# Attention steps regrouped by query head: both key-value heads in one step, and an output kept feature-major

## The edit

A step is now one query head of each key-value head. The two score matmuls of a step read the two halves of the partitions (row groups) and write two PSUM banks; the values are the stationary operand of 64 columns, the transposed exponentials are streamed, and the two heads write the two column halves, so that the outcome stands feature-major. The four transposes of a block's outcome are gone; instead VectorE spreads the reciprocal softmax sums over 512 columns (`divisors_spread`), TensorE turns that tile with four transposes (`divisors_turned`), ScalarE copies the undivided outcome out of PSUM (`before_division`) and VectorE multiplies (`normed`). The exponentials' transposes use one PSUM bank instead of two. The scan of the delta rule gives up one bank, and its matmuls run in three groups, separated by waits, instead of two. The divided blocks 0 and 1 are split later, in step 13 on ScalarE and step 14 on VectorE. Not shown: the convolution's taps count on one semaphore instead of two, and the rotary angles' on another one.

```diff
@@ -344,16 +344,18 @@
         ZERO = unit(18)
         QT = [side(unit(19 + c // 2), c % 2) for c in range(4)]
         KT, VT = side(unit(21), 0), side(unit(21), 1)
-        ON = side(unit(21), 1)
+        YU = [side(unit(a), b) for a, b in ((18, 0), (18, 1), (2, 0), (2, 1))]
         UT, CY, ZT = unit(22), unit(23), unit(24)
         ROTT = side(unit(25), 0)
+        RDEN = [side(unit(25), 0), side(unit(0), 0)]
         VTOK = side(unit(25), 1).rearrange("p (n d) -> p n d", n=4)
         R8, LN8, G8, Z8, T8, X8 = (side(unit(n), a)[0:8] for n, a in ((24, 0), (24, 1), (25, 0), (25, 1), (23, 0), (22, 0)))
         ROWS = C("rows")
         colb = small[:, 0:16].rearrange("p (m h) -> p m h", m=4)
         cole = small[:, 16:64].rearrange("p (m k h) -> p m k h", m=4, k=3)
         egl = small[:, 64:80]
-        mx, negm, rsum, esk, rden = ([small[:, 80 + 16 * n + 8 * a:88 + 16 * n + 8 * a] for a in range(2)] for n in range(5))
+        mx, negm, rsum, esk = ([small[:, 80 + 16 * n + 8 * a:88 + 16 * n + 8 * a] for a in range(2)] for n in range(4))
+        rden = [small[:, 144 + 8 * n:152 + 8 * n] for n in range(2)] + [small[:, 168 + 8 * n:176 + 8 * n] for n in range(2)]
         nsink = small[:, 160:168]
         STEPS = 16
 
...
@@ -383,6 +385,8 @@
         I_FILL = I_DZ
         FILL_BANK = (4, 6)
         OUT_BANK = (0, 1, 3, 4, 0, 1, 0, 1)
+        SCORE_BANKS = ((0, 1), (3, 5))
+        DIVISOR_BANK = (7, 6, 7, 5)
 
         block = ctx.enter_context(nc.Block())
 
...
@@ -808,20 +811,32 @@
                         pe.wait_ge(sem("r_ready"), v)
                     else:
                         pe.wait_ge(sem("state_ready"), 7 * layer + n)
-                    for k in range(2 if n else 1):
-                        if k:
-                            pe.wait_ge(sem("scan_begun"), 6 * layer + n)
-                        for hp in range(2):
-                            for par in range(2):
-                                u = (2 * par + hp) * 4 + n // 2
-                                pr = slice(64 * par, 64 * par + 64)
-                                o = ps[pr, 5 + 2 * hp, 256 + n % 2 * 64:320 + n % 2 * 64]
-                                if k == 0:
-                                    ins = pe.matmul(o, KGAT[cr, u, 0:64], UW[cr, u, 0:64], start=True, stop=(n == 0))
-                                else:
-                                    ins = pe.matmul(o, cmp(NP)[pr, hp * 8 + n % 2 * 4 + n // 2, :], ST[pr, n - 1, hp, :],
-                                                    start=False, stop=True)
-                        ins.then_inc(sem("scan_begun" if n and k == 0 else "scan_done"), 1)
+
+                    def of_chunk(hp, start, stop):
+
+                        for par in range(2):
+                            u, pr, at = (2 * par + hp) * 4 + n // 2, slice(64 * par, 64 * par + 64), 256 + hp * 128 + n % 2 * 64
+                            ins = pe.matmul(ps[pr, 7, at:at + 64], KGAT[cr, u, 0:64], UW[cr, u, 0:64], start=start, stop=stop)
+                        return ins
+
+                    def of_state(hp, start, stop):
+
+                        for par in range(2):
+                            pr, at = slice(64 * par, 64 * par + 64), 256 + hp * 128 + n % 2 * 64
+                            ins = pe.matmul(ps[pr, 7, at:at + 64], cmp(NP)[pr, hp * 8 + n % 2 * 4 + n // 2, :],
+                                            ST[pr, n - 1, hp, :], start=start, stop=stop)
+                        return ins
+
+                    if n == 0:
+                        of_chunk(0, True, True)
+                        of_chunk(1, True, True).then_inc(sem("scan_done"), 1)
+                    else:
+                        of_chunk(0, True, False).then_inc(sem("scan_begun"), 1)
+                        pe.wait_ge(sem("scan_begun"), 12 * layer + 2 * n - 1)
+                        of_state(0, False, True)
+                        of_state(1, True, False).then_inc(sem("scan_begun"), 1)
+                        pe.wait_ge(sem("scan_begun"), 12 * layer + 2 * n)
+                        of_chunk(1, False, True).then_inc(sem("scan_done"), 1)
 
                 def outputs():
 
...
@@ -913,56 +928,61 @@
 
                 def scores(i):
 
-                    n, r, b = i // 4, slice(64 * (i // 2 % 2), 64 * (i // 2 % 2) + 64), i % 2
+                    n, c = i // 4, i % 4
                     lo = P if n == 0 else 0
                     if i >= 2:
                         pe.wait_ge(sem("mx_ready"), STEPS * layer + i - 1)
-                    else:
-                        pe.wait_ge(sem("roped"), 5 * layer + 3 + 2 * b)
-                        pe.wait_ge(sem(f"bank_free{b}"), U_IN[layer] + 8)
-                    for c in range(2):
-                        ins = pe.matmul(ps[:, b, c * 256 + lo:c * 256 + 256], QT[2 * b + c][r, n * P:(n + 1) * P],
+                    if i < 4:
+                        pe.wait_ge(sem("roped"), 5 * layer + 2 + c)
+                    if i == 0:
+                        for b in range(2):
+                            pe.wait_ge(sem(f"bank_free{b}"), U_IN[layer] + 8)
+                    for a in range(2):
+                        r = slice(64 * a, 64 * a + 64)
+                        ins = pe.matmul(ps[:, SCORE_BANKS[i % 2][a], lo:256], QT[c][r, n * P:(n + 1) * P],
                                         KT[r, (n - 1) * P + lo:(n + 1) * P], start=True, stop=True)
                     ins.then_inc(sem("scores_done"), 1)
 
                 def probs_turned(i):
 
-                    n, b = i // 4, i % 2
                     pe.wait_ge(sem("exp_ready"), STEPS * layer + i + 1)
-                    if i >= 2:
-                        pe.wait_ge(sem("pt_ready"), STEPS * layer + i - 1)
-                    for c in range(2):
-                        for kb in range(1 if n == 0 else 0, 2):
-                            ins = pe.transpose(ps[:, 2 + b, c * 256 + kb * P:c * 256 + kb * P + P],
-                                               EX[i % 4][:, c, kb * P:(kb + 1) * P], C("ident"))
+                    if i:
+                        pe.wait_ge(sem("pt_ready"), STEPS * layer + i)
+                    for a in range(2):
+                        for kb in range(1 if i < 4 else 0, 2):
+                            ins = pe.transpose(ps[:, 2, a * 256 + kb * P:a * 256 + kb * P + P],
+                                               EX[i % 4][:, a, kb * P:(kb + 1) * P], C("ident"))
                     ins.then_inc(sem("pt_done"), 1)
 
                 def attend(i):
 
-                    n, a, b = i // 4, i // 2 % 2, i % 2
+                    n, c = i // 4, i % 4
                     first = 1 if n == 0 else 0
                     pe.wait_ge(sem("pt_ready"), STEPS * layer + i + 1)
                     if i == 0:
                         pe.wait_ge(sem("bank_free0"), U_IN[layer] + 9)
-                    elif i % 4 == 0:
-                        pe.wait_ge(sem("on_ready"), 4 * layer + n)
-                    for c in range(2):
-                        at = (2 * b + c) * P + a * 64
-                        for kb in range(first, 2):
-                            ins = pe.matmul(ps[:, 4, at:at + 64], PT[i % 4][:, c, kb, :],
-                                            VTOK[:, n - 1 + kb, 64 * a:64 * a + 64], start=(kb == first), stop=(kb == 1))
+                    elif c == 0:
+                        pe.wait_ge(sem("pv_copied"), 4 * layer + n)
+                    for kb in range(first, 2):
+                        for a in range(2):
+                            ins = pe.matmul(ps[64 * a:64 * a + 64, 4, c * P:(c + 1) * P],
+                                            VTOK[:, n - 1 + kb, 64 * a:64 * a + 64], PT[i % 4][:, a, kb, :],
+                                            start=(kb == first), stop=(kb == 1))
                     ins.then_inc(sem("pv_done"), 1)
 
-                def out_turned(n):
-
-                    pe.wait_ge(sem("on_ready"), 4 * layer + n + 1)
-                    if n:
-                        pe.wait_ge(sem("ylo_ready"), LO_OF[layer][n - 1])
+                def divisors_turned(n):
+
+                    pe.wait_ge(sem("rden_ready"), 4 * layer + n + 1)
+                    if n < 2:
+                        pe.wait_ge(sem("osq_ready"), 2 * v)
+                    elif n == 2:
+                        pe.wait_ge(sem("on_ready"), 4 * layer + 1)
                     else:
-                        pe.wait_ge(sem("state_ready"), 7 * v)
+                        pe.wait_ge(sem("mx_ready"), STEPS * v)
                     for c in range(4):
-                        ins = pe.transpose(ps[:, 5, c * P:(c + 1) * P], ON[:, c * P:(c + 1) * P], C("ident"))
-                    ins.then_inc(sem("ot_done"), 1)
+                        ins = pe.transpose(ps[:, DIVISOR_BANK[n], c * P:(c + 1) * P], RDEN[n % 2][:, c * P:(c + 1) * P],
+                                           C("ident"))
+                    ins.then_inc(sem("rden_turned"), 1)
 
                 def conv_sum(src, waited, done):
 
...
```

(131 more changed lines are left out.)

## The program it belongs to

```python
def swa_attention(q, k, v, sinks):          # q: 8 heads of 64 features, k and v: 2 heads; window and block of 128
    ...
    kb, vb = band(k), band(v)               # for each block of 128 queries, the 256 keys before and in it
    s = jnp.einsum('bnqhgd,bnkhd->bnhgqk', qb, kb, preferred_element_type=jnp.float32) * (HEAD_DIM ** -0.5)
    ...
    s = jnp.where(valid[None, :, None, None], s, -jnp.inf)
    sink = sinks.astype(jnp.float32).reshape(1, 1, ATTN_HKV, ATTN_GROUP, 1, 1)
    m = jnp.maximum(jnp.max(s, axis=-1, keepdims=True), sink)
    p = jnp.exp(s - m)
    p = p / (jnp.sum(p, axis=-1, keepdims=True) + jnp.exp(sink - m))
    o = jnp.einsum('bnhgqk,bnkhd->bnqhgd', p.astype(v.dtype), vb)
    return o.reshape(B, S, ATTN_QW)
...
def token_mixer(h, cos, sin, w_in, ...):
    proj = h @ w_in                         # columns for three parallel branches
    ...
    y_attn = swa_attention(q, k, v, sinks)
    ...
    o = gated_delta_rule(qd, kd, vd, g, beta)         # y_dn: chunks of 64 tokens, a state carried from chunk to chunk
    ...
    u = causal_dwconv(u, cv_dw_w) + cv_dw_b           # y_cv: 31 taps, then layer norm and SiLU
    ...
    return jnp.concatenate([y_attn, y_dn, y_cv], axis=-1) @ w_out
...
    for l in range(DEPTH):                  # 2 layers: mixer, then a dense SwiGLU (layer 0) or 8 experts, top 2 (layer 1)
        ...
```

## Where the time went without the edit

| what | before |
|---|---|
| time, median of 3 runs | 1624.18 us (1619.82 to 1624.78) |
| span of the profiled execution, first to last instruction | 1611.0 us |
| TensorE busy, share of the span | 95% |
| VectorE busy | 73% |
| ScalarE busy | 50% |
| chain that ended last, TensorE's share | 89% |
| mean granted TensorE clock, as a share of full speed | 0.978 |

### Its profile

How to read it: one execution, slowest core, us unless ns; L and a number is a source line. 1 busy time by engine, 2 the same in 40 slices (tenths; PEclk the granted TensorE clock), 3 DMA queues, 4 the chain that set the end, 5 groups by cost and what they waited for, 6 DMA issues and landing times.

```text
span 1611.0 us, 22425 instructions
## 1 busy us (share of the span) xinstructions
PE 1532.8 (95%) x8920; PEld 1211.2 (75%) x8920; DVE 1177.3 (73%) x1453; ACT 804.1 (50%) x937; POOL 59.8 (4%) x49
## 2 busy tenths in 40 slices
PE   6899999989999999998999999699999999999993
PEld 6567877768888888885678768488888888888883
DVE  6777876766666665446578765579999999998994
ACT  2554236442222232224542364577777777777774
POOL 8200000000000000000000000010000000000001
PEclk9999999999999999999999999899999999999996
DMA  8362311436555564531211003499999999999975
GB/s 343 105 234 81 93 53 53 157 131 196 180 177 181 182 193 147 181 106 53 66 47 51 24 28 108 192 365 407 386 390 397 390 389 386 384 389 396 393 272 169
DMA packets 94744, 341.37 MB, mean 212 GB/s; under 512 B 10033, under 2 KB 14129, under 8 KB 91953
## 3 DMA queue, kind: packets, MB, share of 16 engines
q1 hardware_dynamic: 92336, 331.56, 56.7%
q0 software_dynamic: 2304, 8.39, 1.4%
HBM read 317.89 MB, written 22.02 MB: 211 GB/s over the span
## 4 chain that ended last, share of the span: by engine, by line
PE 89%; DVE 4%; ACT 3%; DMA 2%; issue 1%; POOL 0%; SPq 0%; POOLq 0%; ACTq 0%; DVEq 0%
PE ps L623 34%; PE ps L1194 10%; PE ps L1192 10%; PE ps L1193 10%; PE ps L924 2%; DMA scr<-in_ada 2%; DVE scr L1663 2%; PE ps L952 1%; PE ps L781 1%; PE ps L773 1%; PE ps L936 1%; PE ps L636 1%; PE ps L1034 1%; PE ps L594 1%; PE ps L1036 1%
## 5 line engine op out<-in xcount | busy, mean ns | idle before, releaser
L1660 DVE TENSOR_TENSOR wlm<-rawm,hlo 128x2048 fp32r<-128x2048 f32 x120 | 274.7, 2290 | 26.4 <-ACT hlo L1289 24.7
L1233 ACT ACTIVATE whi<-raw 128x1024 fp32r<-128x1024 f32 (+1 forms) x114 | 125.4, 1102 | 316.5 <-PE ps L623 273.0
L1289 ACT ACTIVATE hlo<-rawm 128x2048 fp32r<-128x2048 f32 x120 | 230.0, 1918 | 77.9 <-PE ps L1194 77.9
L623 PE MATMUL ps<-hhi,whi 128*128 128x512 f32 x624 | 255.2, 409 | 2.4 <-ACT sg L1532 2.4
L1670 DVE TENSOR_TENSOR wlo<-raw,whi 128x1024 fp32r<-128x1024 f32 (+1 forms) x114 | 147.1, 1291 | 146.7 <-ACT whi L1233 144.6
L623 PE MATMUL ps<-hhi,wlo 128*128 128x512 f32 x624 | 249.0, 399 | 0.0
L623 PE MATMUL ps<-hlo,whi 128*128 128x512 f32 x624 | 247.7, 397 | 0.0
L1193 PE MATMUL ps<-wlm,xgh 128*128 128x512 f32 x480 | 188.0, 392 | 0.0
L1660 DVE TENSOR_TENSOR wlm<-rawm,whm 128x2048 fp32r<-128x2048 f32 x60 | 137.6, 2293 | 27.9 <-ACT whm L1289 27.8
L623 PEld LDWEIGHTS ps<-hhi,whi 128*128 128x128 f32 x624 | 118.2, 189 | 42.0 <-issue 12.7
L1192 PE MATMUL ps<-hlo,xgh 128*128 128x512 f32 x360 | 143.8, 399 | 0.6 <-issue 0.6
(11 more groups left out here) (330 smaller groups left out, 2564.5 us busy)
## 6 DMA issues: line engine op xcount, KB each, us to landing
rawm<-in_wm SPq DMA_DIRECT2D x360, 512.0 KB, 7.4
raw<-in_w SPq DMA_DIRECT2D x98, 512.0 KB, 3.6
adah<-in_ada SPq DMA_DIRECT2D x56, 512.0 KB, 4.4
scr<-in_ada SPq DMA_DIRECT2D x20, 1024.0 KB, 6.3
raw<-in_w SPq DMA_DIRECT2D x16, 704.0 KB, 4.2
xs<-scr SPq DMA_DIRECT2D x15, 512.0 KB, 5.5
ys<-yb SPq DMA_DIRECT2D x15, 512.0 KB, 8.5
xg<-xs SPq DMA_DIRECT2D x14, 512.0 KB, 7.0
```

The costliest lines, as they stand in the source:

```text
L623: ins = pe.matmul(ps[:, b, :], a, r[:, k0 + k, :], start=(start and first and k == ks[0] and n == 0), stop=(stop and last and k == ks[-1] ...
L1233: act.activation(whi[:, slot, 0:width], raw[:, slot, 0:width], ACT.Copy).then_inc(sem("hi_ready"), 1)
L1289: act.activation(hi_pair(q), raw_pair(q), ACT.Copy).then_inc(sem("him_ready"), 1)
L1660: return dve.tensor_tensor(out, a, b, op)
```

## Forecast, written ahead of the run

TensorE was to bound the attention until the delta rule's outputs end, VectorE behind them. The terms -4.8 + 4 + 1 to 1.5 gave about +0.5 us a layer, +1 us in all: 1625 us, range 1614 to 1632.

## On the chip

Change in run time: +0.59%.

| what | before | changed |
|---|---|---|
| median of 15 runs each | 1619.82 us (1614.77 to 1624.85) | 1627.99 us (1625.60 to 1632.68) |
| ratio to before, 95% interval | | 1.0059 (1.0044 to 1.0075) |
| span of the profiled execution | 1611.0 us | 1625.9 us |
| mean granted TensorE clock | 0.978 | 0.968 |

The change is slower by 0.59%.

What follows compares the result with a forecast made beforehand.

Steps and rivals of the forecast that it cites:

- The place: Attention: TensorE alone sets the pace until the delta rule's outputs end; behind them VectorE, held at the second spreading.
- The gain ahead of the outputs: Before the delta rule's outputs end, where TensorE sets the pace: about 4.8 us a layer gained.
- The scores: Attention steps on TensorE: score matmuls fall by about 0.5 us a step, from 1.06 us.
- the values: Attention steps on TensorE: value matmuls fall by about 0.34 us a step, from 0.84 us.
- a step of the delta rule's scan: Delta rule's scan: the extra wait costs about 0.2 us in each of six steps.
- Two tiles in different halves of the array: TensorE: tiles in different halves overlap, as four half-width tiles in the scan take 0.40 us, little more than one latency.
- The loss behind the outputs: Behind the delta rule's outputs, VectorE's list: the convolution's sum comes about 4 us later after the outputs than before.
- The tail: Last step: sums, spreading, transposes and values in a row, with two blocks split first; 1 to 1.5 us a layer more.
- VectorE's splits of two blocks: Last step: VectorE splits two blocks first, part of the tail's about 1 us more.
- The sum: Whole attention: -4.8 + 4 + 1 to 1.5 is about +0.5 us a layer, +1 us in all.
- the likeliest case, no change: Whole kernel: time within 0.3% of before, chance 0.47.
- The strongest case against it: VectorE keeps pace with shorter TensorE steps, half of 10 us a layer stays, ending at 1614 us; chance of faster 0.28.

## Looking back

### Why the prediction was right on the place and wrong on the size

The main cause: a copy that waits for ScalarE stands in the middle of VectorE's list, and the work behind it waits too. It is the second spreading of divisors, which copies a block's reciprocal softmax sums over 512 columns. VectorE stood idle for 8.27 us ahead of it, and the time from the end of the delta rule's outputs to the convolution's first sum rose from 19.1 to 26.1 us in layer 0. With this spreading moved from step 8 to step 10, and nothing else, the kernel took 1616.9 us instead of 1628.0, 0.9995 (0.9975 to 1.0015) of the time before the change. The same wait put alone into the kernel before, without any of the regrouping, made it slower by 1.06% (0.76 to 1.36).

The prediction added up a gain ahead of the outputs' end, a loss behind it and a longer tail (from the convolution's first sum to the output projection).

- **The place was right.** It was said that TensorE sets the pace up to the end of the delta rule's outputs, that VectorE takes over behind it, and that the second spreading waits for ScalarE's copy and holds back the maxima and taps behind it. The trace shows VectorE idle for 8.27 us at that copy and its work behind the outputs risen from 13.5 to 17.9 us.
- **The gain ahead of the outputs was 2.9 us a layer, not 4.8.** The scores fell by 0.43 us a step and not by 0.5, the values by 0.25 and not by 0.34, and a step of the delta rule's scan rose by 0.29 us and not by 0.2. Two tiles in different halves of the array were taken to cost little more than one. The Trainium skill, page "TensorEngine Tiling (Array Packing)", section "Theoretical Speedup", gives up to 2 times for a dimension of 64 or less; this trace shows 1.7 times for the scores (1.06 to 0.63 us) and 1.4 times for the values (0.84 to 0.59 us, with the operands exchanged).
- **The loss behind the outputs was 7.0 us a layer, not 4.** This is the step that failed most. VectorE's list was counted, but the sum had no term for TensorE's clock in the chain behind the outputs. Idle for up to 3.05 us at a time and then working at half clock (1.2 of 2.4 GHz), it took 3.29 us for the convolution's sum instead of 1.79, and 3.44 us instead of 1.77 for the delta rule's. The granted clock of the stretch fell from 1.00 to 0.80. The Trainium skill, page "TensorE: Matmul & The Clock Gate", section "Part 1: The HAM clock gate", says that half speed is the default state and that activity releases it; the fall in this stretch, where TensorE was idle for 5.4 of 26.1 us, agrees with that; a projection granted 0.86 right behind 12.84 busy us of 13.40, told below, does not. With TensorE's idle stretches filled with extra matmuls the stretch was 25.1 us instead of 26.1, and the filling matmuls themselves held up the chain by about 1.3 us; so about 2.3 us of the 7.0 are the clock's, an estimate from the chains of waits of the two kernels. The 4.7 us that are left for VectorE's list and its wait are close to the 4 that were forecast.
- **The tail grew by 2.8 us in layer 0 and 2.2 us in layer 1, not by 1 to 1.5.** The forecast had VectorE's splits of two blocks into a high and a low part ahead of the last maxima and the last block's divisors in a row. The splits are worth 1.2 us by the trace of the run in which they were moved. The clock was left out here too: the last transposes and values ran at half clock and the second sum in part (2.10 us against 1.82), and with TensorE's idle stretches filled the tail of layer 0 was 1.4 us shorter.
- **The sum** was forecast as about +0.5 us a layer. With the measured terms it is -2.9 + 7.0 + 2.8 = +6.9 us in layer 0 and -2.9 + 6.9 + 2.2 = +6.2 us in layer 1, in two single profiles; the medians are 8.2 us apart. The range of 1614 to 1632 us held the 1628.0 us; the likeliest case, no change, did not come. That 1625 lies only 3 us from 1628.0 is in part luck: it was counted from the 1624.18 us of three runs, and the median of fifteen runs of the kernel before is 1619.82 us. The change itself was forecast as +1 us.
- **The strongest case against it** was that VectorE keeps pace and half of TensorE's gain stays. With the spreading in its later place VectorE does keep pace (19.2 us behind the outputs in layer 0, as before), but the 2.9 us gained in front went again in the tail: 3.3 us in layer 0 (15.3 against 12.0) and 2.2 us in layer 1 (14.1 against 11.9). Only with the splits moved as well was the kernel faster than before beyond the interval, 0.9975 (0.9956 to 0.9994).

What stays open: the changed profile has some 2.8 us more between the two layers at a lower clock, and no run was made for it.

### What to carry to other kernels

VectorE worked through its list in order here: ready taps and maxima stood behind a copy that waited for 8.27 us. An instruction that waits for a late producer is paid for by everything behind it, so put it where its producer is done, behind work that is ready. When a change shortens one engine's steps, count the next engine's list from the point where it takes over, with its waits. If the first engine will be idle there and it is TensorE, give its work a price at half clock too: here the clock cost about 2.3 us in one stretch, while with the spreading moved the same stretch kept a clock of 1.00 with 3.2 us of idle time. To test such a cause, move the one instruction, and put its wait alone into the kernel before.

### What was not expected of the hardware

Keeping TensorE busy did not keep its clock, in layer 0 of the one profile of the filled kernel. With its gaps filled with extra matmuls it was busy for 12.84 of 13.40 us at a granted clock of 1.00, and the output projection that followed at once, 12.24 of 12.30 us busy, was granted 0.86 on average: its first nine matmuls of 512 columns began 0.43 us apart, where 0.23 us is their pace at full clock. No run here shows why. The kernel before began the same projection with the same few microseconds of small matmuls ahead of it at full clock.
